# Causal mask as a product on TensorE, squares on ScalarE, scores stored in halves

## The edit

The causal mask becomes 0 or -1e9 (bf16) and is added to the scores in PSUM by a product with the identity, ahead of the product of keys and queries; the four multiplications by VectorE per item go. ScalarE squares queries, keys and gated values; VectorE keeps the sums. The scores of an item are stored as two halves of 1024 columns, each with a semaphore of its own, and the stores of XTo have a semaphore for each of the two buffers. The score loads for the routing come one period earlier. GpSimd's casts wait for the sampled tokens' cached keys and values (kv_all) ahead of item 2's casts, not of item 4's, and don't wait for xn at items 3 to 5.

```diff
-            def store_scores(i):
+            def store_scores(i, half):
                 Pn, m = rows(i), sub_of(i)
-                sp.wait_ge(s["R_out"], 4 * body_items(i))
-                sp.dma_start(out=Ss[128 * m:128 * m + Pn, :], in_=Sst[0:Pn, :]).then_inc(s["S_st"], 16)
+                cols = slice(half * 1024, half * 1024 + 1024)
+                sp.wait_ge(s["R_out"], 4 * (i - 1) + 2 * half + 2)
+                sp.dma_start(out=Ss[128 * m:128 * m + Pn, cols], in_=Sst[0:Pn, cols]).then_inc(s["SB_st" if half else "SA_st"], 16)
...
                 if 1 <= t - 4:
-                    store_scores(t - 4)
-                if t == SPOS + 2:
+                    store_scores(t - 4, 1)
+                if i <= LAST:
+                    store_xn2(i)
+                if t == SPOS + 1:
...
                 if i <= LAST:
-                    store_xn2(i)
+                    store_scores(i, 0)
...
             for i in range(1, NT + 1):
-                if 2 <= i < 6:
+                if i == 2:
                     pool.wait_ge(s["xn"], each(i))
                 elif i >= 6:
                     pool.wait_ge(s["xn"], each(i - 2))
-                if i == 4:
+                if i == 2:
                     pool.wait_ge(s["kv_all"], 32)
...
+            def masked_scores(bank, mask, keys, queries):
+                pe.matmul(bank[:, :].rearrange("p (j t) -> p j t", j=4), lhsT=identb[:, :], rhs=mk_b[:, mask, :].unsqueeze(1).to_broadcast([128, 4, 128]), start=True, stop=False)
+                pe.matmul(bank[:, :], lhsT=keys, rhs=queries, start=False, stop=True).then_inc(s["sc_ps"], 1)
...
-                    pe.wait_ge(s["pt"], e0 + 2 * kv + 2)
+                    pe.wait_ge(s["ex"], e0 + 2 * kv + 2)
...
+                    act.wait_ge(s["qks"], each(i - 1))
...
+                act.activation(out=qkt[0:Pn, 512:640], in_=F1[0:Pn, 0:128], func=AF.Square)
                 act.copy(out=qk[0:Pn, 512:640], in_=F1[0:Pn, 0:128])
...
+                    act.activation(out=qkt[0:Pn, 0:512], in_=F0[0:Pn, 0:512], func=AF.Square)
                     act.copy(out=qk[0:Pn, 0:512], in_=F0[0:Pn, 0:512]).then_inc(s["q_out"], 1)
...
+                    if i >= 2:
+                        act.wait_ge(s["gvn"], body_items(i - 1))
+                    act.wait_ge(s["gv_out"], body_items(i))
+                    act.activation(out=gvt[0:Pn, :], in_=gvg2[sl][0:Pn, :], func=AF.Square).then_inc(s["gv_sq"], 1)
...
-                if us[0] == 0 and i >= 2:
-                    act.wait_ge(s["S_st"], 16 * (i - 1))
+                if i >= 2:
+                    act.wait_ge(s["SA_st" if us[0] == 0 else "SB_st"], 16 * (i - 1))
...
-                v.tensor_tensor(out=qkt[0:Pn, :], in0=qk[0:Pn, :], in1=qk[0:Pn, :], op=ALU.mult).then_inc(s["fd"], 1)
...
-                v.tensor_tensor(out=gvt[0:Pn, :], in0=gvg[0:Pn, :], in1=gvg[0:Pn, :], op=ALU.mult).then_inc(s["md"], 1)
...
-                        v.tensor_tensor(out=PT[:, ix, :].rearrange("p (j t) -> p j t", j=4), in0=PT[:, ix, :].rearrange("p (j t) -> p j t", j=4),
-                                        in1=mk_b[:, 2 if ix % 2 else mprev, :].unsqueeze(1).to_broadcast([128, 4, 128]), op=ALU.mult).then_inc(s["pt"], 1)
...
-                    v.wait_ge(s["XT_st"], 16 * (i - 1))
+                    v.wait_ge(s[f"XT_st{i % 2}"], 16 * ((i - 1) // 2))
...
-                    v.tensor_copy(out=mk_b[:], in_=mk_f[:]).then_inc(s["setup_d"], 1)
+                    v.tensor_scalar(out=mk_b[:], in0=mk_f[:], scalar1=-1.0, scalar2=1e9, op0=ALU.add, op1=ALU.mult).then_inc(s["setup_d"], 1)
```

## The computation

```python
q, k, v, u, gv = jnp.split(rms_norm(x, norm_mix_w) @ w_in, SPLITS, axis=-1)
q = rope(rms_norm(q.reshape(B, S, 8, 64), q_norm_w), pos)      # k the same, 2 heads
gv = rms_norm(gelu(gv).reshape(B, S, 8, 64), gm_v_norm_w)
# attention: blocks of 128 queries over their own and the previous 128 keys, with a sink
s = einsum(q, k) * 64 ** -0.5
s = jnp.where(mask, s, NEG_INF)
p = jnp.exp(s - m)
attn = einsum(p / (p.sum() + jnp.exp(sink - m)), v)
gm = gelu(u) * (tril(W_s) @ gv + b_s)                          # chunks of 128
h = x + concat(rms_norm(attn), rms_norm(gm)) @ w_out
# experts: 8 heads, scores of 2 x 128 half keys each, top 16 of their sums
xn = rms_norm(h, norm_ffn_w)
s = (xn @ w_query) . sub_keys                                  # 2048 scores per token
y = h + sum_k softmax(best)_k * gelu(expert_u[e_k] . xn) * expert_v[e_k]
```

## Where the time went without the edit

| | before |
|---|---|
| median time (3 runs) | 2932.31 us (2928.61 to 3303.03) |
| profiled execution | 2937.75 us, span 2936.2 us, core 4 |
| PE busy | 2441.4 us (83%) |
| DVE busy | 1645.4 us (56%) |
| ACT busy | 920.1 us (31%) |
| POOL busy | 409.8 us (14%) |
| chain that ended last | PE 68%, DMA 17%, DVE 7% |
| DMA queue 0 (casts, by GpSimd) | 77.60 MB, 22.4% of 16 engines' span |
| DMA queue 1 (SyncE) | 488.42 MB, 52.6% |

### Profiler output for the unedited kernel

One profiled execution on the slowest core, in us unless ns is written; L12 is line 12 of the kernel. 1 busy time (PEld: TensorE's weight loads), 2 busy tenths in 40 slices (PEclk: granted clock), 3 DMA queues, 4 the chain that ended last, 5 costly groups with the idle time before them and its releaser, 6 DMA issues.

```text
span 2936.2 us, 50353 instructions; the slowest of 8 cores (2913.9 to 2936.2 us)
## 1 busy us (share of the span) xinstructions
PE 2441.4 (83%) x15144; PEld 1319.3 (45%) x15144; DVE 1645.4 (56%) x4918; ACT 920.1 (31%) x1907; POOL 409.8 (14%) x103
## 2 busy tenths in 40 slices
PE   3716444542686999999999999999999999999998
PEld 1403212221343565555555555555555555555543
DVE  4615557664775777566675575765756654331111
ACT  3514224331453333233233332322323323221111
POOL 2010031230200221120220202202102020000000
PEclk8658776776888999999999999999999999999999
DMA  9999999999935886666576676666666666657778
GB/s 179 125 141 142 135 143 138 142 149 135 154 94 193 265 280 207 217 207 216 195 234 210 207 232 201 216 210 203 216 217 204 208 200 205 205 194 216 221 226 272
DMA packets 192512, 569.24 MB, mean 194 GB/s; under 512 B 48352, under 2 KB 53632, under 8 KB 189648
## 3 DMA queue, kind: packets, MB, share of 16 engines
q1 hardware_dynamic: 168816, 488.42, 52.6%
q0 software_dynamic: 23440, 77.60, 22.4%
HBM read 605.25 MB, written 107.48 MB: 243 GB/s over the span
## 4 chain that ended last, share of the span: by engine, by line
PE 68%; DMA 17%; DVE 7%; issue 4%; another core or an unknown queue 2%; ACT 2%; SPq 1%; DVEq 0%; POOL 0%; ACTq 0%; POOLq 0%
PE p_T L783 29%; PE p_O L811 11%; DMA Ss<-s_Sst 10%; PE p_M L811 9%; PE p_T L811 5%; PE p_F L811 4%; PE p_F L738 4%; PE p_O L626 3%; DMA s_UTb<-UTs 2%; DMA s_Sb<-Ss 1%; DMA s_win_b<-win 1%; DMA XTs<-s_XTo 1%; PE p_M L800 1%; PE p_F L559 1%
## 5 line engine op out<-in xcount | busy, mean ns | idle before, releaser
L783 PE MATMUL p_T<-s_XTr,s_UTb 128*128 128x384 bf16 (+3 forms) x6144 | 1023.4, 310 | 18.1 <-DMA s_UTb<-UTs 15.3
L1041 ACT ACTIVATE s_HT<-p_T 128x384 bf16<-128x384 f32 (+3 forms) x768 | 350.8, 457 | 1417.4 <-PE p_T L783 1417.4
L783 PEld LDWEIGHTS p_T<-s_XTr,s_UTb 128*128 128x128 bf16 x6144 | 582.9, 98 | 444.4 <-issue 33.7
L1470 DVE TENSOR_TENSOR s_HT<-s_HT,s_WT 128x128 bf16<-128x128 bf16 (+2 forms) x1024 | 273.5, 288 | 708.9 <-ACT s_HT L1041 708.3
L517 POOL TENSOR_TENSOR s_Ge<-s_iotaf,s_Gd 128x128 f32<-128x128 f32 (+1 forms) x17 | 353.2, 20778 | 1488.2 <-DVE s_Gd L1385 1488.2
L811 PE MATMUL p_O<-s_Vb,s_HT 128*128 128x512 bf16 x1536 | 459.5, 381 | 3.3 <-DVE s_hb L1435 3.3
L811 PE MATMUL p_M<-s_Vb,s_HT 128*128 128x512 bf16 x1280 | 416.8, 379 | 2.5 <-DVE s_hb L1435 2.5
L971 ACT CAST s_WT<-p_F 128x512 bf16<-128x512 f32 x512 | 295.9, 581 | 19.6 <-PE p_F L738 19.1
L811 PE MATMUL p_F<-s_Vb,s_HT 128*128 128x512 bf16 x640 | 242.5, 379 | 2.7 <-DVE s_hb L1435 2.7
L811 PE MATMUL p_T<-s_Vb,s_HT 128*128 128x512 bf16 x640 | 242.6, 379 | 0.0
L738 PE MATMUL p_F<-s_Ab,s_Bb 128*128 128x128 bf16 x2064 | 199.4, 221 | 16.7 <-ACT s_WT L971 9.7
(11 more groups left out here) (187 smaller groups left out, 1968.6 us busy)
## 6 DMA issues: line engine op xcount, KB each, us to landing
s_UTb<-UTs SPq DMA_DIRECT2D x384, 512.0 KB, 5.1
s_Vb<-Vs SPq DMA_DIRECT2D x384, 512.0 KB, 3.8
UTs<-UT POOLq DMA_DIRECT2D x32, 1024.0 KB, 135.6
Vs<-Vv POOLq DMA_DIRECT2D x32, 1024.0 KB, 145.2
Ss<-s_Sst SPq DMA_DIRECT2D x16, 1024.0 KB, 24.2
s_Sb<-Ss SPq DMA_DIRECT2D x64, 256.0 KB, 5.2
s_xt<-xp SPq DMA_DIRECT2D x17, 512.0 KB, 14.4
y_p<-s_ht SPq DMA_DIRECT2D x16, 512.0 KB, 25.8
```

The lines of the kernel that those rows point to most:

```text
L783: mm = pe.matmul(A[:, c0:c1], lhsT=UTb[q % NRP][:, n % 2, dc * 128:(dc + 1) * 128], rhs=XTr[:, dc, base + c0:base + c1], start=(dc == 0), ...
L1041: act.activation(out=HT[n % 3][:, c0:c1], in_=A[:, c0:c1], func=AF.Gelu).then_inc(s["gelu"], 1)
L1470: last = v.tensor_tensor(out=hv, in0=hv, in1=WT[:, s0:s1, n % NCH, :], op=ALU.mult)
```

## A guess before measuring

Transfers were taken to bound the front, about the first 925 us. Gains of 70, 35 and 15 us sum to 120, cut by full DMA engines to 65 to 70: 2865 us, between 2825 and 2912.

## On the chip

Run time went down by 1.2%.

Median 2895.76 us (2894.29 to 2897.14) against 2933.48 us of the kernel before on the same chip: ratio 0.9877, 95% interval 0.9857 to 0.9896. That is 36 us or 1.2% less, faster than before but within 2%. The ratio compares fast runs alone; one of the four runs of the kernel before, 3303.03 us, was a slow one, with cores of one die at a lower granted clock. The profiled execution's slowest core, core 7, has a span of 2895.1 us against 2936.2.

The account below looks back on a forecast made before the run.

Parts of the forecast that it names:

- The cached keys land earlier: Early front: sampled tokens' cached keys land perhaps 35 us earlier, as fewer casts stand ahead of them.
- The wait for the score store mostly leaves the chain: Front: score stores hold 27.4% of 1100 us, about 300 us; halves get about a period each to land.
- Ten periods of 46 us become 39: Front, 347 to 809 us: periods of about 46 us shrink to nearer 39, ten of them giving some 70 us.
- VectorE's 3 us an item are worth 15 us: Front: VectorE loses multiplications and squares, about 3 us an item, of which a third may count, some 15 us.
- The floor of 860 us, from the sum of the DMA shares: End of front: full transfers keep the experts' stage from starting at speed before about 860 us instead of 925.
- The way to the other side: Front's end: gains only lengthen queues, casts end some 30 us later; near 2920 us, within 2% (chance 0.37).

## Looking back

### Why the prediction held in its range and missed in its likeliest case

The prediction was 2865 us, 2825 to 2912, with a chance of 0.60 for faster by over 2%. The measured 2895.76 us is in the range, on the upper side, and the gain is 36 us where 67 were expected. Within 2% had been given 0.37.

**The main cause.** The change takes no byte out of the front, and the end of the front is held by the volume of the transfers, above all by GpSimd's casts of the expert weights. With half of these casts left out the kernel before took 0.9466 of its time, 157 us less. The change did bring the front forward: at the store of the new prompt keys, after h of the last item but one, it was 72.5 us ahead (792.5 us against 865.0). But the casts were not done then. The experts' first loads stood behind them, and of the lead 31.6 us were left at the last score product. The parts of the change win only as far as this end goes: only the new waits of GpSimd's casts (held back until the cached keys have landed, then not paced for three items) gave 0.9895, everything else without them 0.9903, both together 0.9877 and not the 0.980 of a sum. The volume isn't the whole account, though. With half of the casts left out of both kernels the change again won 36 us, and not more.

**The cached keys land earlier: right, and mis-sized.** 35 us were put on it, and it was 49.4 (VectorE casts the keys at 154.7 us instead of 204.1). It was the one stretch where fewer transfers stood in line, with a DMA share of 0.86 instead of 0.99. That the casts ahead of the keys had delayed them is shown by the kernel before with half the casts: its keys were there at 156.5 us with the old waits.

**The wait for the score store mostly leaves the chain: wrong.** Halving the store and giving each half a period to land was expected to take it off the chain, where it had 27.4% of the first 1100 us. It has 28.9% there after the change, and single waits of over 40 us as before. A half has more time, but with all 16 engines full it took longer to land: 512 KB in 33.8 us, where the whole 1024 KB had taken 24.2, and an item's x took 30.6 instead of 14.4. That goes with the halves and not with the casts' waits: x took 14.2 us with only the casts' waits changed, 36.7 with all but these, and 17.0 with the scores stored whole in the kernel after. The smaller packets explain little of it, as SyncE's queue moved 25.57 MB from 300 to 780 us with halves and 27.14 MB with whole stores. The rest fits transfers of SyncE standing behind each other.

Storing the scores whole gave 0.9888 against 0.9877, no measurable difference in the end. ScalarE's waits for the store were 57 us longer and those for x gone, and the front was even 23 us further at the store of the new prompt keys (769.3 us against 792.5). So the halves did not speed the front while the casts ran; they rather cost it time, which the wait for the end of the casts hid. On another chip the same program as the kernel after reached this point at 811.4 us, so that differences under some 20 us say nothing here, but this one is then 42 us.

The Trainium skill, page "DMA: Bandwidth & Descriptors", section "Issuing engines are not separate DMA queues", says that transfers issued by Sync, Scalar and GpSimd run on the same 16 engines and interleave. The traces agree: leaving out half of GpSimd's casts cut the landing of SyncE's whole score store from 24.2 to 12.0 us, with nothing changed in SyncE's own program but which rows of the weights it reads later.

**Ten periods of 46 us become 39: wrong, for the halves at least.** From the keys' cast to the store of the new prompt keys it took 661.0 us before and 637.8 after, 23 us less where 70 were expected. With only the casts' waits changed it took 664.7, with all but these 649.3, and with the scores stored whole in the kernel after 616.8. Two chips gave 637.8 and 656.1 for the same program, so of these only the last is clearly shorter: the periods can shrink while the transfers are full, but the halves are not what does it. What the prediction left out is what came next: to the last score product it took 48 us before and 89 after, and so from the keys' cast to there 709.0 before and 726.8 after. With half of the casts left out the stretch to the store of the new keys went from 555.9 to 538.6 us, and the front's end came 26 us earlier, with the keys landing at the same time.

**VectorE's 3 us an item are worth 15 us: wrong, in size.** With mask and squares back on VectorE, and PE's added products and ScalarE's added squares gone, the kernel took 0.9888, 3 us more than the change and inside the intervals. So the added products and squares, which the prediction put into idle time, show no net cost either. The 73.3 us that PE had waited for masked exponentials did go, but only 21.2 us of them came back with the masking. The longest wait, 47.0 us, came of VectorE standing 45.5 us for a score load of the routing. The change issues these loads a period earlier, which the prediction gave no term. VectorE's waits for them fell from 89.5 to 13.7 us. What that is worth in the whole time was not tested alone, and that it carries most of the 29 us won without the casts' waits is likely, not shown.

**The floor of 860 us, from the sum of the DMA shares: right in kind, 20 us short.** The experts' first product with V weights started at 886.3 us. The prediction counted 855 us of work and 25 us of idle time and put the floor at 860, not at their sum, 880. Up to 850 us the shares of the kernel after sum to 843 us of work, against 818 before: the engines were full for about 40 us longer (0.93 at 800 to 860 us, where it had been 0.25). The tail did the rest. After the casts were done, about 35 us more of score products, stores and first loads followed, with the share at 0.77 between 860 and 925 us. The idle time by the held-back casts was 14 us, where 25 had been put.

**The way to the other side came true in its mechanism and not in its size.** It said that the casts would end some 30 us later, take the experts' first loads with them and move the wait from the score stores to x and the experts' loads. Of the casts 4.44 MB were still to be moved at 800 us where it had been 0.79, the transfers stayed full about 40 us longer, ScalarE waited 84.8 us for x, and SyncE stood 43 us at the issue of the experts' first loads (804 to 847 us), with a score store behind them. It was given 2920 us. That stall looks like the thief of the missing 30 us, and isn't: with those loads moved behind the last score store it was gone, and the kernel took 0.9861, no different from 0.9877. Over the eight cores the last score product started at 854 to 871 us instead of 866 to 882, and the first window of the experts' stage (its first 43 steps) ended no earlier, at 961 to 982 us against 958 to 974.

Of the 38.6 us won by the end of the first window, 7 come within that window (94.3 us before, 87.3 after, from the first V product to the last). On the slowest cores it takes 94 to 95 us in the kernels with whole stores and 86 to 89 in those with halves, but 95.4 with halves and the experts' first loads moved last, and in the kernel before it differs from core to core, 87 to 94 us. What sets it was not isolated.

### What to carry to other kernels

Where the DMA share is at 1 over a whole stage, sum the work behind it before pricing any wait: splitting a store or relieving an engine turns one wait for a transfer into another, and parts that each win alone needn't add. Measure where the front stands before its end as well as at it: a lead of 72.5 us, and one of 96 with whole stores, ended as 31.6 and 25 us, since the bulk transfers weren't done. Leave out part of the largest stream to learn in one run what it costs (here 157 us of 2949). What can help without taking bytes out is order: holding bulk transfers back for the moment in which a small, urgent load must pass, and letting them run unpaced afterwards, won 31 us with two changed lines. Moving the experts' first loads behind the last score store won nothing. And look behind a wait for an engine: 47.0 us of waiting for a mask were a late load in front of it, not the mask's 0.416 us.

### What the runs showed of the hardware

A store of half the bytes took longer to land than the whole one (33.8 us for 512 KB against 24.2 us for 1024 KB) under full DMA engines, and half as long (6.3 against 12.0 us) with half of the casts left out. Per MB, SyncE's queue took 4.1 us of all 16 engines with the halves and 3.5 with whole stores (21.8% of 480 us for 25.57 MB, 20.0% for 27.14 MB). The issue of a plain load by SyncE, mostly 0.3 to 0.8 us, took 19.37 and 22.69 us while the casts filled the engines, for loads of turned tokens in rows of 128 and of 16 bf16; with whole stores three such issues took 18.99, 38.49 and 20.82 us. After the casts the first two took 0.78 and 3.22 us. In the kernel before, the casts took about 8.5 us of all 16 engines per MB (65.7% of 1000 us for 77.60 MB), and SyncE's queue about 3.6 us per MB (25.3% for 70.10 MB). Two instructions that only issue transfers can thus block their engine for 42 us, about one period of the front, and everything behind it in program order waits as well.
